# One scheduling pass instead of three, buffer keys instead of stage fences, and a window on PSUM allocation

## The edit

The whole record is scheduled as one segment: the fences are gone. Where a buffer of a later stage lies on memory of an earlier one, its first write now names the keys that lie there; `gg`, `vc` and `mix` use one key in all stages. PSUM banks are handed out in a window: an operation that opens a bank may be placed only while fewer than W older ones (by order of record) still lack theirs. W is 6, and a smaller one if the scheduler finds no bank. The instructions themselves are the same.

```diff
     def finalize(self):
+        last = None
+        for w in (6, 5, 4, 3, 2, 1):
+            self.bank_window = w
+            self.prog = {e: [] for e in ("pe", "act", "dve", "pool", "sp")}
+            try:
+                self._finalize_once()
+                _SIM["W"] = w
+                return
+            except RuntimeError as ex:
+                last = ex
+        raise last
+
+    def _finalize_once(self):
...
+        import bisect
+        alloc_pending = sorted(op_alloc.keys())
+        W = self.bank_window
...
                         if i in op_alloc:
+                            if bisect.bisect_left(alloc_pending, i) >= W:
+                                continue
...
                 if bsel is not None:
+                    alloc_pending.remove(i)
...
+        def alias_once(buf, keys):
+            if buf in _aliased:
+                return []
+            _aliased.add(buf)
+            return list(keys)
...
-        S.fence("PA")
...
-                yield from g_prenorm(slot, n, CV_GMLP, mix, ["mixB"], extra=["R1"])
+                yield from g_prenorm(slot, n, CV_GMLP, mix, ["mix"], extra=["R1"])
...
-                 reads=["wup_b", "R1a"], writes=[f"wu{ws}"], sem=f"d_wu{ws}")
+                 reads=["wup_b"], writes=[f"wu{ws}"] + alias_once(f"wu{ws}", ["w_in_a", "w_in_b"]), sem=f"d_wu{ws}")
...
-                 reads=["wdn_b", "R1"], writes=[f"wd{ws}"], sem=f"d_wd{ws}")
+                 reads=["wdn_b"], writes=[f"wd{ws}"] + alias_once(f"wd{ws}", [f"tp{8 + 4 * ws + q}" for q in range(4)]), sem=f"d_wd{ws}")
...
-                S.op("act", lambda e, pu=pu, tb=tb: e.activation(out=t_relu[:, tb, :n], in_=pu[:, :n], func=AF.Relu), reads=[puk, "R1"], writes=[f"t_relu{tb}"])
+                S.op("act", lambda e, pu=pu, tb=tb: e.activation(out=t_relu[:, tb, :n], in_=pu[:, :n], func=AF.Relu), reads=[puk], writes=[f"t_relu{tb}"] + alias_once(f"t_relu{tb}", [["xcb0", "xcb1"], ["xcb2", "xcb3"], ["ys.0", "ys.1"]][tb]))
...
-                     reads=[f"t_relu{tb}", "R1"], writes=[f"hT.{f}"])
+                     reads=[f"t_relu{tb}"], writes=[f"hT.{f}"] + alias_once(f"hT.{f}", ["w_out"] if f < 16 else [f"tp{(f - 16) // 2}"]))
...
-                    S.fence("R1a")
...
-        S.fence("R1")
```

More of the change, by code:

```diff
@@ L524, in bank @@
             return vb, vb.key
+        _aliased = set()
+        def alias_once(buf, keys):
[3 more added lines that the diff above has]
+            return list(keys)
         def cv(c, n=1):
@@ L698, in g_gate @@
                 yield
-                S.op("act", lambda e, pgt=pgt, j=j: e.activation(out=gg[:, j, :n], in_=pgt[:, :n], func=AF.Gelu_apprx_tanh), reads=[pgtk, "PA"], writes=[f"gg.{j}"])
+                S.op("act", lambda e, pgt=pgt, j=j: e.activation(out=gg[:, j, :n], in_=pgt[:, :n], func=AF.Gelu_apprx_tanh), reads=[pgtk, "PA"], writes=[f"tp{12 + j}"])
                 yield
@@ L788, in g_chains @@
                     S.op("dve", lambda e, j=j, s=s: e.tensor_tensor(out=gg[:, j, :n], in0=gg[:, j, :n], in1=T(s, 4)[:, :n], op=ALU.mult),
-                         reads=[f"gg.{j}", K(s, 4)], writes=[f"gg.{j}"])
+                         reads=[f"tp{12 + j}", K(s, 4)], writes=[f"tp{12 + j}"])
                     yield
@@ L898, in g_Bfinal @@
             xk = f"xb{slot}"
-            S.op("act", lambda e: e.activation(out=mix[:, :, :n], in_=x[:, :, :n], func=AF.Square), reads=[xk, "R1"], writes=["mixB"], c=0.2 + 0.0008 * 8 * n)
+            S.op("act", lambda e: e.activation(out=mix[:, :, :n], in_=x[:, :, :n], func=AF.Square), reads=[xk, "R1"], writes=["mix"], c=0.2 + 0.0008 * 8 * n)
             yield
@@ L906, in mmf @@
                 return ins
-            S.op("pe", mmf, reads=["mixB", "onesM"], writes=[pk], c=pe_c(8, n))
+            S.op("pe", mmf, reads=["mix", "onesM"], writes=[pk], c=pe_c(8, n))
             yield
@@ L986, in g_AT1 @@
                 S.op("act", lambda e, j=j, pc=pc: e.activation(out=vc[:, j, :n], in_=pc[:, :n], func=AF.Identity, bias=cv(CV_DWB + j)),
-                     reads=[pck, "cvec", "PA"], writes=[f"vc.{j}"])
+                     reads=[pck, "cvec", "PA"], writes=[f"tp{16 + j}"])
                 yield
@@ L991, in g_AT1 @@
                 yield
-                S.op("dve", lambda e, j=j: e.tensor_copy(out=ys[:, j, :n], in_=vc[:, j, :n]), reads=[f"vc.{j}", "ys"], writes=[f"ys.{j}"])
+                S.op("dve", lambda e, j=j: e.tensor_copy(out=ys[:, j, :n], in_=vc[:, j, :n]), reads=[f"tp{16 + j}", "ys"], writes=[f"ys.{j}"])
                 yield
@@ L1023, in g_AT1 @@
                 S.op("pool", lambda e, j=j: e.tensor_tensor(out=vc[:, j, :n], in0=vc[:, j, :n], in1=mean_t[:, :n], op=ALU.subtract),
-                     reads=[f"vc.{j}", "tp0"], writes=[f"vc.{j}"])
+                     reads=[f"tp{16 + j}", "tp0"], writes=[f"tp{16 + j}"])
                 yield
                 S.op("dve", lambda e, j=j: e.tensor_tensor(out=vc[:, j, :n], in0=vc[:, j, :n], in1=rc_t[:, :n], op=ALU.mult),
-                     reads=[f"vc.{j}", "tp2"], writes=[f"vc.{j}"])
+                     reads=[f"tp{16 + j}", "tp2"], writes=[f"tp{16 + j}"])
                 yield
@@ L1030, in g_AT1 @@
                 S.op("act", lambda e, j=j: e.activation(out=vc[:, j, :n], in_=vc[:, j, :n], func=AF.Silu, scale=cv(CV_LNG + j), bias=cv(CV_LNB + j)),
-                     reads=[f"vc.{j}", "cvec"], writes=[f"vc.{j}"])
+                     reads=[f"tp{16 + j}", "cvec"], writes=[f"tp{16 + j}"])
                 yield
-            S.op("act", lambda e: e.activation(out=ys[:, 0:4, :n], in_=gg[:, :, :n], func=AF.Square), reads=[f"gg.{j}" for j in range(4)] + ["ys"], writes=YS[0:4], c=0.2 + 0.0008 * 4 * n)
+            S.op("act", lambda e: e.activation(out=ys[:, 0:4, :n], in_=gg[:, :, :n], func=AF.Square), reads=[f"tp{12 + j}" for j in range(4)] + ["ys"], writes=YS[0:4], c=0.2 + 0.0008 * 4 * n)
             yield
-            S.op("act", lambda e: e.activation(out=ys[:, 4:8, :n], in_=vc[:, :, :n], func=AF.Square), reads=[f"vc.{j}" for j in range(4)] + ["ys"], writes=YS[4:8], c=0.2 + 0.0008 * 4 * n)
+            S.op("act", lambda e: e.activation(out=ys[:, 4:8, :n], in_=vc[:, :, :n], func=AF.Square), reads=[f"tp{16 + j}" for j in range(4)] + ["ys"], writes=YS[4:8], c=0.2 + 0.0008 * 4 * n)
             yield
@@ L1062, in g_AT1 @@
                 S.op("dve", lambda e, j=j: e.scalar_tensor_tensor(out=mix[:, j, :n], in0=gg[:, j, :n], scalar=cv(CV_GR + j), in1=rr_t[:, :n], op0=ALU.mult, op1=ALU.mult),
-                     reads=[f"gg.{j}", "tp3", "cvec"], writes=["mix"])
+                     reads=[f"tp{12 + j}", "tp3", "cvec"], writes=["mix"])
                 yield
@@ L1066, in g_AT1 @@
                 S.op("dve", lambda e, j=j: e.scalar_tensor_tensor(out=mix[:, 4 + j, :n], in0=vc[:, j, :n], scalar=cv(CV_GC + j), in1=rk_t[:, :n], op0=ALU.mult, op1=ALU.mult),
-                     reads=[f"vc.{j}", "tp4", "cvec"], writes=["mix"])
+                     reads=[f"tp{16 + j}", "tp4", "cvec"], writes=["mix"])
                 yield
```

## The computation

```python
def _layer(x, ...):
    hn = _rmsnorm(x, norm_mix)
    z = hn @ w_in
    xr, gate, glu_v, glu_g = jnp.split(z, [512, 1024, 1536], axis=-1)
    xr_c, new_conv = _causal_dwconv(xr, conv_state, rnn_conv_w, rnn_conv_b)   # 4 taps
    hr, new_h = _rglru(xr_c, h_state, ...)          # two small gate matmuls, exp, sqrt, a scan over time
    y_rnn = hr * jax.nn.gelu(gate)
    v = glu_v * jax.nn.sigmoid(glu_g)
    vc, new_dw = _causal_dwconv(v, dw_state, dw_w, dw_b)                      # 31 taps
    y_conv = jax.nn.silu(_layernorm(vc, ln_conv_g, ln_conv_b))
    mix = jnp.concatenate([_rmsnorm(y_rnn, out_norm_rnn), _rmsnorm(y_conv, out_norm_conv)], axis=-1)
    x = x + mix @ w_out
    hm = _rmsnorm(x, norm_mlp)
    x = x + jnp.square(jax.nn.relu(hm @ w_up)) @ w_down
```

## Where the time went without the edit

| | |
|---|---|
| time, median of 2 (range) | 1198.29 us (1195.39 to 1201.2) |
| the profiled execution: time, span | 1194.44 us, 1192.9 us |
| spans of the 8 cores | 1177.5 to 1192.9 us |
| busy: PE, ACT, DVE, POOL | 914.6, 469.0, 441.1, 169.6 us |
| PE busy of 258 to 594 us (A: four tiles of 512) | 280.0 us |
| PE busy of 594 to 694 us (end of A) | 50.6 us |
| PE busy of 694 to 1193 us (B), granted clock | 473.7 us, 0.98 |
| 160 and 96 up-projection matmuls of one tile of B | 28.67 and 17.21 us |

### Its profile

One profiled execution on the slowest core, in us unless ns is written; L12 is line 12 of the kernel. 1 busy time (PEld: TensorE's weight loads), 2 busy tenths in 40 slices (PEclk: granted clock), 3 DMA queues, 4 the chain that ended last, 5 costly groups with the idle time before them and its releaser, 6 DMA issues.

```text
span 1192.9 us, 15032 instructions; the slowest of 8 cores (1177.5 to 1192.9 us)
## 1 busy us (share of the span) xinstructions
PE 914.6 (77%) x4884; PEld 457.0 (38%) x4884; DVE 441.1 (37%) x787; ACT 469.0 (39%) x689; POOL 169.6 (14%) x293
## 2 busy tenths in 40 slices
PE   0655441399399589859948279999999999999993
PEld 0221121144144234314425245555555555555551
DVE  3366681221741652273164333224134122322412
ACT  0365771344923943681384733023123204203301
POOL 2277700101100200200020001001001001001100
PEclk9977675599599889969967589999999999999997
DMA  9945589702103403000203375455744856855071
GB/s 176 221 115 72 77 114 176 117 18 44 28 1 141 71 0 142 1 0 1 80 1 142 134 258 193 165 193 193 253 181 166 291 175 193 276 177 185 27 234 58
DMA packets 51130, 151.82 MB, mean 127 GB/s; under 512 B 6512, under 2 KB 18160, under 8 KB 40816
## 3 DMA queue, kind: packets, MB, share of 16 engines
q1 hardware_dynamic: 39280, 127.53, 32.0%
q0 software_dynamic: 11776, 23.33, 13.7%
HBM read 156.75 MB, written 34.22 MB: 160 GB/s over the span
## 4 chain that ended last, share of the span: by engine, by line
PE 67%; ACT 11%; DMA 8%; issue 6%; DVE 4%; POOL 3%; DVEq 0%; POOLq 0%; ACTq 0%
PE ps L867 19%; PE ps L887 19%; PE ps L969 9%; PE ps L645 9%; PE ps L1080 5%; DMA r<-w_in_b 5%; POOL Ddw L589 2%; DMA wdn_b<-w_dn 2%; DVE hn L635 2%; PE ps L723 1%; PE ps L629 1%; ACT hn L623 1%; DMA wup_b<-w_up 1%; ACT r L1030 1%; ACT L773 1%
## 5 line engine op out<-in xcount | busy, mean ns | idle before, releaser
L645 PE MATMUL ps<-hn,r 128*128 128x512 bf16 (+3 forms) x896 | 170.9, 352 | 91.5 <-DVE hn L635 48.8
L867 PE MATMUL ps<-hn,r 128*128 128x424 bf16 (+1 forms) x1280 | 231.4, 343 | 6.5 <-DVE hn L635 6.5
L887 PE MATMUL ps<-r 128*128 128x424 bf16 (+1 forms) x1280 | 229.8, 342 | 6.7 <-DVE r L874 5.7
L867 PEld LDWEIGHTS ps<-hn,r 128*128 128x128 bf16 x1280 | 125.7, 98 | 111.1 <-issue 8.8
L887 PEld LDWEIGHTS ps<-r 128*128 128x128 bf16 x1280 | 124.9, 98 | 111.1 <-issue 8.7
L645 PEld LDWEIGHTS ps<-hn,r 128*128 128x128 bf16 x896 | 77.8, 108 | 182.2 <-issue 116.2
L872 ACT ACTIVATE r<-ps 128x424 f32<-128x424 f32 (+1 forms) x160 | 82.6, 522 | 136.0 <-PE ps L867 126.7
L874 DVE TENSOR_TENSOR r<-r 128x424 bf16<-128x424 f32 (+1 forms) x120 | 71.0, 598 | 146.4 <-ACT r L872 146.4
L969 PE MATMUL ps<-vb,Ddw 128*128 128x512 bf16 (+1 forms) x620 | 114.2, 349 | 0.0
L874 POOL TENSOR_TENSOR r<-r 128x424 bf16<-128x424 f32 (+1 forms) x40 | 36.2, 904 | 416.2 <-ACT r L872 416.2
L635 DVE SCALAR_TENSOR_TENSOR hn<-xb,cvec_s,rs 128x512 bf16<-128x512 f32 (+5 forms) x128 | 73.4, 640 | 50.5 <-ACT rs L615 49.4
(11 more groups left out here) (108 smaller groups left out, 776.8 us busy)
## 6 DMA issues: line engine op xcount, KB each, us to landing
r<-wup_b SPq DMA_DIRECT2D x40, 1024.0 KB, 5.8
r<-wdn_b SPq DMA_DIRECT2D x40, 1024.0 KB, 5.8
xb<-xT SPq DMA_DIRECT2D x8, 2048.0 KB, 21.6
wup_b<-w_up POOLq DMA_DIRECT2D x8, 1024.0 KB, 11.8
wdn_b<-w_dn POOLq DMA_DIRECT2D x8, 1024.0 KB, 8.6
x1s<-xb SPq DMA_DIRECT2D x4, 2048.0 KB, 7.2
xb<-x1s SPq DMA_DIRECT2D x3, 1696.0 KB, 8.0
yT<-xb SPq DMA_DIRECT2D x3, 1696.0 KB, 8.4
```

What stands on the lines that cost most here:

```text
L645: ins = e.matmul(ps[:, :n], lhsT=w_in[:, k, m * 128:(m + 1) * 128], rhs=hn[:, k, :n], start=(k == 0), stop=(k == 7))
L867: ins = e.matmul(pu[:, :n], lhsT=wu[ws][:, k, mi * 128:(mi + 1) * 128], rhs=hn[:, k, :n], start=(k == 0), stop=(k == 7))
L887: ins = e.matmul(pd[:, :n], lhsT=wd[ws][:, k, :], rhs=hT[:, k, :n], start=(k == 0), stop=(k == 31))
```

## Timing with the edit

Run time went down by 1.7%.

The changed kernel took 1177.15 us (median of 11 runs); the kernel before, run beside it, took 1196.43 us (median of 10). The ratio is 0.9827, with a 95% interval of 0.9800 to 0.9854. Two of those 11 runs and one of those 10 fell in a slow state, in which the cores of one die show a lower granted clock; ratios and intervals here leave slow runs out, medians keep them. The cores now span 1157.9 to 1173.5 us.

A forecast was written before the change was run, and what follows sets the result against it. TensorE was taken to bound B and much of A, with a ScalarE-bound stretch in each 512-token tile of A. The sum was 1198 - 20 - 7 - 3 + 8 = 1176 us, range 1146 to 1212 us.

The forecast's parts named there:

- 3 us at the start of A: Start of stage A: without the fence, the first stage's recurrence can overlap the halo, saving 3 us.
- 20 us in four tiles of A: 512-token tiles of A: the window starts the recurrence's ScalarE work earlier, under TensorE work, saving 5 us each, 20 us.
- 7 us where A ends: From A's end to B's first up-projections: priorities that see stage B, and no fence, save 7 us.
- 8 us paid back in B: Stage B: the window delays the final norm's sum and next prenorm, costing up to 3.7 us in three tiles, counted 8.
- The way to the other side: In-projections ahead of mixer norms' sums delay A's out-projection; no gain in A, B stalls: 1224 us; 0.20 for over 2% slower.

## Afterwards

### Why the time came out as forecast, and the terms did not

Forecast were 1176 us, and the kernel took 1177.15. The total was right by luck; of its four terms not one was measured as it stood. Three causes, each measured by a run of its own, make up the outcome. The removal of the first fence changed an order on GpSimd: with nothing but two weight casts recorded later, the kernel before took 1170.6 us instead of 1195.4, and with that fence alone put back the changed kernel took 1200.9 us. The window on PSUM banks gains as much: put alone into the kernel before, it gave 1174.2 instead of 1196.6 us. Against them stands the removal of the two later fences: with them put back, the changed kernel took 1147.7 instead of 1177.2 us.

The terms are read from marks on PE's timeline: the start of the first 31-tap convolution of each of the four 512-token tiles of A, the mixer's stage (the first of them is the first mark), and the first up-projection of B, the MLP's stage.

- **"3 us at the start of A", by overlapping the recurrence with the halo: ten times too small, since the main cause was another.** The first mark came 30.9 us sooner (227.0 instead of 257.9 us). Before, GpSimd waited 26.3 us for a cast to land with a copy of 0.2 us behind it, and PE was idle for 25.0 us on account of that copy. With the fence there, the scheduler placed that waiting cast in front of the copy; without the fence it placed it behind. Its cost formula gives a cast 7.2 us to land (2.0 + 1,048,576 bytes / 200,000), where the one waited for took 26.7 us; whether a truer figure would have mended the order was not tried. With the fence kept and the casts moved, the first mark came at 232.0 us, so the order on GpSimd is worth 26 us of the 31. The overlap that was forecast did come, with the halo's in-projection at 181.4 us instead of 187.2; it is worth at most the other 5 us, which is also within what this mark differs by between cores. GpSimd's busy share of 14% drew no attention to it; the rows to look for were a PE wait of 25 us in one piece and the GpSimd timeline in it.
- **"20 us in four tiles of A", since the window spreads the convolutions and ScalarE starts earlier: the mechanism right, the net wrong.** With the window alone the three steps between the marks of neighbouring tiles became 13.8 us shorter (4.6 each, 5 forecast) and the one from the fourth tile to B 9.9, and ScalarE was busy 16.7 of 24 us under the convolutions, where it was 7.5 of 27. In the changed kernel the same three steps are 12.5 us longer than before (319.9 instead of 307.4), because three out-projections of the first tile slip behind the next tile's convolutions. That holds back a store, and so the load of the tile after next, and PE is idle for 31.8 us. Store and load also met a weight cast and took 12.7 and 13.2 us, where they took 7.5 and 9.2 with the out-projections forced ahead; so forced, the kernel took 1148.6 us. The forecast asked only what the new order does to ScalarE, and not what it does to the store that frees a slot.
- **"7 us where A ends", from priorities that see B: not borne out.** The step from the fourth tile to B, in which the fourth tile's 5 us of the term above lie too, went from 128.5 to 126.1 us. The window alone made it 118.6 with all fences kept, and the window with only the first fence out 118.8. Scheduling past that point gave nothing and took 7 us there, of which 4.9 came back when the out-projections were forced ahead (121.2 us).
- **"8 us paid back in B": false, by a misreading of the rule.** I took the window to let no more than five up-projections pass a norm's sum that has no bank yet, which would delay the next tile. But the window counts older operations that still lack a bank; one such norm is one of six, and every up-projection that passes gets its bank and is counted no more. B took 500.5 us instead of 499.1, and 20 up-projections still passed the norm's sum.
- **The way to the other side** (in-projections ahead of the mixer's norms delay the out-projection, and B stalls, 1224 us) named a late out-projection, which came. But what held it up were the next tile's convolutions and not in-projections; it came with the removal of the later fences and not with the window alone; and B didn't stall.

So the total fitted because errors cancelled. Forecast were -3 at the start, -20 in the tiles, -7 at the end of A and +8 in B, together -22; the spans show -30.9 at the start, +12.5 in the three steps between tiles, -2.4 from the fourth tile to B and +1.4 in B, together -19.4 us.

### What to carry to other kernels

When a change touches only the order, look at every long single wait on the bounding engine and follow it through the engine that is hardly busy: on GpSimd here, one instruction that waited on a DMA held all that stood behind it in the queue, and a scheduler whose cost table is kind to DMAs may put it there. Ask of a new order also when it frees the slot that the next load needs, since a few matmuls moved past a long block can delay a store, a load and a whole tile. A total that fits proves no term of a sum; here fences out in one place were worth 24 us and in another cost 29.

### What the runs showed of the hardware that I had not expected

The same kind of cast (`wdn_b`, 1024 KB written) landed 7.8 us after its issue at best, 8.6 in the median and 26.7 at worst in the kernel before. The worst was the one at the end of the first stage, where the DMA engines' share was 0.91 (187 to 216 us); the load of a 512-token tile, issued at the same time, took 28.0 us. In the kernel after, a cast issued at 372.7 us took 18.6 us to land, and beside it the store of a tile took 12.7 us and a load 13.2; a tile later, with no cast beside them, they took 7.6 and 9.4 us. The Trainium skill, in "DMA: Bandwidth & Descriptors", section "Issuing engines are not separate DMA queues", says that DMAs run on the same 16 engines and interleave, whichever engine started them; the longer store, load and cast agree. The wait that the program put on one cast was thus three times as dear in the crowded stretch (26.7 us) as in the median (8.6).
